# Shifted value rows by an on-chip copy, and the third head's keys in two loads

## The diff under test

The DRAM tensor of all value rows is gone. Once tile k is made, its rows 0 to n-2 are copied from on-chip memory to rows 1 to n-1 of its place, and its last row to row 0 of the next tile's place, by a second DMA. The last value rows of the two query groups are stored to a small DRAM tensor. The subtraction in place waits for all copies that read the tile. Tile k's copy is issued when tile k is made, where the read-back stood one tile later. The keys of head 2 are loaded in two pieces: columns 0 to 1679 behind value tile 14, the last 384 in the old place. Some semaphores are shared to make room.

```diff
@@ -849,7 +849,8 @@
     pe_unit, act_unit, added = sem("pe_unit"), sem("act_unit"), sem("added")
     mid_ready, counted = sem("mid_ready"), sem("counted")
     dve_step, sel_ready, sel_st = sem("dve_step"), sem("sel_ready"), sem("sel_st")
-    v_st = [sem(f"v_st{i}") for i in range(2)]
+    row_in = [sem(f"row_in{i}") for i in range(PREVIOUS)]
+    vlast_st = sem("vlast_st")
     previous_in = [sem(f"previous_in{i}") for i in range(PREVIOUS)]
     v_zero, v_done, row_read = sem("v_zero"), sem("v_done"), sem("row_read")
     meta_zeroed = sem("meta_zeroed")
@@ -884,20 +885,37 @@
 
     def previous_values(sp, k):
 
-        if k == 0:
-            sp.wait_ge(v_zero, 1)
         if k >= PREVIOUS:
             sp.wait_ge(v_done, k - PREVIOUS + 1)
-        if k < PREVIOUS:
-            sp.wait_ge(v_st[k % 2], 16 * ((PREVIOUS + 2 - k % 2) // 2))
-        else:
-            sp.wait_ge(v_st[k % 2], 16 * (k // 2 + 1))
-        c0, n = key_tile(k)
-        a = 1 if k == 0 else 0
-        sp.dma_start(previous_place(k)[a:n], scr["v_c"][c0 + a - 1:c0 + n - 1, :]).then_inc(previous_in[k % PREVIOUS], 16)
+        rows, place = value_place(plain, w_raw, k), previous_place(k)
+        n = key_tile(k)[1]
+        sp.dma_start(place[1:n].rearrange("p (k n) -> p k n", k=4), rows[0:n - 1]).then_inc(previous_in[k % PREVIOUS], 16)
+
+    def last_row(sp, k):
+
+        if k + 1 >= PREVIOUS:
+            sp.wait_ge(v_done, k + 2 - PREVIOUS)
+        n = key_tile(k)[1]
+        sp.dma_start(previous_place(k + 1)[0:1].rearrange("p (k n) -> p k n", k=4),
+                     value_place(plain, w_raw, k)[n - 1:n]).then_inc(row_in[k % PREVIOUS], 16)
+
+    def last_values(sp, g):
+
+        k = group_keys(g) // P
+        n = key_tile(k)[1]
+        sp.dma_start(scr["v_last"][g:g + 1].rearrange("a (k n) -> a k n", k=4), value_place(plain, w_raw, k)[n - 1:n]).then_inc(vlast_st, 16)
 
     def difference(pool, k):
         pool.wait_ge(previous_in[k % PREVIOUS], 16 * (k // PREVIOUS + 1))
+        if k == 0:
+            pool.wait_ge(v_zero, 1)
+        else:
+            pool.wait_ge(row_in[(k - 1) % PREVIOUS], 16 * ((k - 1) // PREVIOUS + 1))
+        if k < TILES - 1:
+            pool.wait_ge(row_in[k % PREVIOUS], 16 * (k // PREVIOUS + 1))
+        for g in range(GROUPS):
+            if k == group_keys(g) // P:
+                pool.wait_ge(vlast_st, 16 * (g + 1))
         v = value_place(plain, w_raw, k)
         previous = previous_place(k)[0:key_tile(k)[1]].rearrange("p (k n) -> p k n", k=4)
         nc.gpsimd.tensor_tensor(v, previous, v, ALU.subtract).then_inc(v_done, 1)
@@ -930,6 +948,7 @@
             for m in range(1, HEADS // 2):
                 load_query_pair(sp, scr["q_c"][1], early_in["queries"][1][m], m, early_in["q_in"][1][m])
         elif k == 14:
+            load_stick_keys(sp, scr, 2, h_hi[:, 2, :], early_in["kc_in"][2], 0, key_tile(k)[0])
             for m in (1, 2):
                 load_query_pair(sp, scr["q_c"][0], early_in["queries"][0][m], m, early_in["q_in"][0][m])
 
@@ -943,16 +962,15 @@
                 dst = scr["k_c"][part, 2 * m:2 * m + 2, :, c0:c0 + n].rearrange("k d n -> (k d) n")
                 sp.dma_start(dst, stage[:, u % STAGES, part, 0:n]).then_inc(stored[u % STAGES], 16)
             return
-        c0, n = key_tile(c)
-        if c == PREVIOUS_FROM:
-            for k in range(PREVIOUS):
+        if c == TILES - 1:
+            sp.wait_ge(vlast_st, 16)
+        if c in [group_keys(g) // P for g in range(GROUPS)]:
+            last_values(sp, int(c == TILES - 1))
+        if c >= PREVIOUS_FROM:
+            for k in {PREVIOUS_FROM: range(PREVIOUS), PREVIOUS_FROM + 1: range(PREVIOUS, c + 1)}.get(c, (c, )):
                 previous_values(sp, k)
-        elif c == PREVIOUS_FROM + 1:
-            previous_values(sp, PREVIOUS)
-        sp.dma_start(scr["v_c"][c0:c0 + n, :].rearrange("p (k n) -> p k n", k=4),
-                     value_place(plain, w_raw, c)).then_inc(v_st[c % 2], 16)
-        if c > PREVIOUS_FROM:
-            previous_values(sp, c - 1)
+                if k < TILES - 1:
+                    last_row(sp, k)
         load_early(sp, c)
 
     def product(pe, u, part):
@@ -1231,8 +1249,6 @@
 
     def late_store(sp, n):
         store(sp, len(prods) - LATE + n)
-        if n == LATE - 1:
-            previous_values(sp, TILES - 1)
 
     def wait_scores_taken(engine):
 
@@ -1256,8 +1272,7 @@
 
     def wait_values_stored(engine):
 
-        for i in range(2):
-            engine.wait_ge(v_st[i], 16 * ((TILES + 1 - i) // 2))
+        engine.wait_ge(vlast_st, 16 * GROUPS)
 
     return block, ps, Seam(late_product, late_high_part, late_store, late_difference, wait_scores_taken, wait_choice_made, wait_keys_stored,
                            wait_products_taken, wait_products_made, wait_differences, wait_values_stored)
@@ -1316,10 +1331,10 @@
         return [g for g, (_, tiles) in enumerate(self.groups) if tiles == ("out", c)][0]
 
 
-def load_stick_keys(sp, scr, h, place, signal):
+def load_stick_keys(sp, scr, h, place, signal, a=0, b=NKEY):
 
     for part in range(2):
-        sp.dma_start(place[DH * part:DH * part + DH, :].bitcast(F32), scr["k_c"][part, h]).then_inc(signal, 16)
+        sp.dma_start(place[DH * part:DH * part + DH, a:b].bitcast(F32), scr["k_c"][part, h, :, a:b]).then_inc(signal, 16)
 
 
 def values_place(plain, key_raw, k, h):
@@ -1416,11 +1431,10 @@
         for n in range(LATE):
             seam.late_store(sp, n)
         load_query_pair(sp, scr["q_c"][0], queries[0][3], 3, q_in[0][3])
-        load_stick_keys(sp, scr, 2, kc[2], kc_in[2])
+        load_stick_keys(sp, scr, 2, kc[2], kc_in[2], key_tile(14)[0])
         seam.wait_values_stored(sp)
         for g in range(GROUPS):
-            last = group_keys(g) - 1
-            sp.dma_start(v_last[:, g, :], scr["v_c"][last, :].rearrange("(m p) -> p m", p=P),
+            sp.dma_start(v_last[:, g, :], scr["v_last"][g].rearrange("(m p) -> p m", p=P),
                          allow_slow_non_contiguous=True).then_inc(vlast_in, 16)
         sp.dma_start(gate[:], scr["gate"][:, :, 8:12, :].rearrange("g p c q -> p g c q")).then_inc(gate_in, 16)
         for h in range(3, HEADS):
@@ -1466,8 +1480,8 @@
                 pe.wait_ge(act_unit, u - SLOTS + 1)
             else:
                 seam.wait_scores_taken(pe)
-            pe.wait_ge(kc_in[h], 32)
-            pe.wait_ge(q_in[g][h // 2], 32)
+            pe.wait_ge(kc_in[h], 64 if h == 2 else 32)
+            pe.wait_ge(q_in[g][h // 2], early_in["q_count"][g][h // 2])
             for half, a, b in halves(c0, c1):
                 for part in range(2):
                     ins = nc.tensor.matmul(slot(u)[:, half, :], queries[g][h // 2][:, part, h % 2, :], kc[h][:, a:b], start=part == 0, stop=part == 1)
@@ -2264,7 +2278,7 @@
     scr["v_b"] = dram("v_b", (OWN_KEYS, KV_B * DH))
     scr["c"] = dram("c", (2, P, NKEY))
     scr["k_c"] = dram("k_c", (2, HEADS, DH, NKEY))
-    scr["v_c"] = dram("v_c", (NKEY, HEADS * DH))
+    scr["v_last"] = dram("v_last", (GROUPS, HEADS * DH))
     scr["gate"] = dram("gate", (GROUPS, P, 12, P))
     scr["sel"] = dram("sel", (GROUPS, P, NKEY), BF16)
     return scr
@@ -2321,10 +2335,12 @@
 
         with ExitStack() as both:
             places = shared_places(nc, both)
+            query_sems = [both.enter_context(nc.semaphore(f"q_in{i}")) for i in range(5)]
             early_in = {
                 "queries": [pair_places(h_hi[:, 0, 0:2 * HEADS * P], False),
                             pair_places(qi[:].rearrange("p t h q -> p (t h q)"), True)],
-                "q_in": [[both.enter_context(nc.semaphore(f"q_in{g}_{m}")) for m in range(HEADS // 2)] for g in range(GROUPS)],
+                "q_in": [[query_sems[i] for i in order] for order in ((0, 1, 1, 2), (3, 4, 4, 4))],
+                "q_count": [[32, 64, 64, 32], [32, 96, 96, 96]],
                 "kc_in": [both.enter_context(nc.semaphore(f"kc_in{h}")) for h in range(HEADS)],
                 "hidden": key_raw[:, KT // 2:, :].rearrange("p k n -> p (k n)").bitcast(BF16),
                 "hidden_in": both.enter_context(nc.semaphore("hidden_in"))}
```

## The computation

```python
z = jnp.einsum('bqhd,bshd->bhqs', qb, k).astype(jnp.float32) * D_HEAD ** -0.5
causal = (pos[None, :] < qpos[:, None])[None, None]
sp = jnp.where(causal, jax.nn.softplus(z), 0.0)
tail = lax.cumsum(sp, axis=3, reverse=True)
a = jnp.exp(jnp.where(causal, z - tail, -jnp.inf))
return jnp.einsum('bhqs,bshd->bqhd', a.astype(v.dtype), v)
...
y = jnp.concatenate([y_a.reshape(b, lp, W_A) * jax.nn.silu(g_a),
                     y_b.reshape(b, lp, W_B) * jax.nn.silu(g_b),
                     y_c.reshape(b, lp, W_C) * jax.nn.silu(g_c)], axis=-1)
return x + jnp.einsum('bte,ed->btd', y, w_out).astype(x.dtype)
```

## Where the time went without the edit

| | |
|---|---|
| time, median of 3 runs | 718.29 us (716.76 to 720.07) |
| the profiled execution | 720.42 us, span of its slowest core 718.7 us |
| spans of the 8 cores | 704.7 to 718.7 us |
| TensorE busy | 632.4 us (88%) |
| VectorE busy | 422.0 us (59%) |
| ScalarE busy | 344.5 us (48%) |
| GpSimd busy | 79.5 us (11%) |
| read from DRAM, written | 66.18 MB, 22.50 MB |
| mean granted clock of TensorE, cores | 0.953 to 0.964 |

### One profiled run, no edit

One profiled execution on the slowest core, in us unless ns is written; L12 is line 12 of the kernel. 1 busy time (PEld: TensorE's weight loads), 2 busy tenths in 40 slices (PEclk: granted clock), 3 DMA queues, 4 the chain that ended last, 5 costly groups with the idle time before them and its releaser, 6 DMA issues. The chain is left out here.

```text
span 718.7 us, 11557 instructions; the slowest of 8 cores (704.7 to 718.7 us)
## 1 busy us (share of the span) xinstructions
PE 632.4 (88%) x4427; PEld 563.5 (78%) x4427; DVE 422.0 (59%) x707; ACT 344.5 (48%) x657; POOL 79.5 (11%) x49
## 2 busy tenths in 40 slices
PE   2877998997777999999999999799978989998695
PEld 1876998997766899999688888677766879887584
DVE  4562564547734735799999937286754535343443
ACT  4442563646644644144443125366655847556241
POOL 0000000000001220101204414120040410000000
PEclk9988998999986999999999999899999999999898
DMA  8999675614232272223225885999600200000351
GB/s 217 257 218 249 191 202 183 192 54 151 83 96 66 59 182 102 77 96 100 78 70 157 212 194 145 217 234 272 146 29 0 89 30 2 2 1 1 130 193 59
DMA packets 92789, 90.50 MB, mean 126 GB/s; under 512 B 8927, under 2 KB 82063, under 8 KB 91326
## 3 DMA queue, kind: packets, MB, share of 16 engines
q1 hardware_dynamic: 92734, 89.76, 45.0%
HBM read 66.18 MB, written 22.50 MB: 123 GB/s over the span
## 5 line engine op out<-in xcount | busy, mean ns | idle before, releaser
L465 PE MATMUL p_ps<-h_hi 128*128 128x256 f32 (+1 forms) x240 | 72.8, 303 | 13.8 <-DVE p_stage L669 6.5
L465 PE MATMUL p_ps<-h_lo,h_hi 128*128 128x256 f32 (+1 forms) x240 | 70.9, 295 | 0.0
L465 PE MATMUL p_ps<-h_hi,h_lo 128*128 128x256 f32 (+1 forms) x240 | 70.2, 292 | 0.0
L1583 DVE TENSOR_TENSOR_SCAN m_rem<-m_rem,key_raw 128x1024 f32<-128x1024 f32 x16 | 36.6, 2287 | 45.4 <-ACT m_rem L1536 45.4
L465 PEld LDWEIGHTS p_ps<-h_hi 128*128 128x128 f32 x240 | 48.0, 200 | 15.6 <-issue 12.3
L980 PE MATMUL b_ps<-h_hi,m_w_hi 128*128 128x416 f32 (+1 forms) x160 | 56.5, 353 | 0.4 <-DVE m_stage L1206 0.4
L1159 DVE TENSOR_SCALAR_CACHE_REDUCE plain_ki<-plain_first_keys,b_mids 128x2064 f16<-128x2064 f32 x24 | 56.5, 2355 | 0.0
L980 PE MATMUL b_ps<-h_lo,m_w_hi 128*128 128x416 f32 (+1 forms) x160 | 56.3, 352 | 0.0
L980 PE MATMUL b_ps<-h_hi,m_w_lo 128*128 128x416 f32 (+1 forms) x160 | 56.2, 352 | 0.0
L980 PE MATMUL b_ps<-m_w_hi,h_hi 128*128 128x512 f32 (+1 forms) x136 | 53.4, 392 | 1.3 <-DVE m_stage L1206 1.3
L980 PE MATMUL b_ps<-m_w_lo,h_hi 128*128 128x512 f32 (+1 forms) x136 | 53.9, 397 | 0.0
(11 more groups left out here) (255 smaller groups left out, 1521.5 us busy)
## 6 DMA issues: line engine op xcount, KB each, us to landing
p_xt<-in_x SPq DMA_DIRECT2D x16, 512.0 KB, 6.6
plain_h_hi<-in_w_own SPq DMA_DIRECT2D x15, 512.0 KB, 6.5
plain_h_lo<-in_w_own SPq DMA_DIRECT2D x15, 512.0 KB, 6.9
s_k_c<-m_stage SPq DMA_DIRECT2D x32, 208.0 KB, 2.3
h_hi<-s_k_c SPq DMA_DIRECT2D x12, 516.0 KB, 16.8
key_raw<-in_w_key SPq DMA_DIRECT2D x8, 512.0 KB, 4.7
s_v_c<-plain_h_lo SPq DMA_DIRECT2D x16, 256.0 KB, 2.7
plain_h_lo<-s_v_c SPq DMA_DIRECT2D x16, 256.0 KB, 3.5
```

The costliest lines, as they stand in the source:

```text
L465: ins = nc.tensor.matmul(out, w, h, start=k == 0 and j == 0, stop=k == KT - 1 and j == 2)
L1583: nc.vector.tensor_tensor_scan(upper[:, ::-1], upper[:, ::-1], hidden[:, ::-1], 1.0, ALU.mult, ALU.max).then_inc(upper_done, 1)
```

## Measured

| | before | after |
|---|---|---|
| time, median of 4 runs | 718.75 us (716.76 to 720.07) | 877.37 us (874.17 to 880.23) |
| the profiled execution | 720.42 us | 875.92 us |
| its slowest core's span | 718.7 us | 874.1 us |
| TensorE busy | 632.4 us | 636.5 us |
| read from DRAM, written | 66.18 MB, 22.50 MB | 61.96 MB, 18.27 MB |

A forecast was written before the change was run, and what follows sets the result against it. TensorE was taken to bound the kernel between value products and sweep; 5.1 us of pause and about 2 us of slow matmuls, less returning VectorE waits, gave 6.3 us: from 718.3 to 712.0 us, range 708.5 to 716.0 us.

The forecast's parts named there:

- the copies, their one-row companions and GpSimd's subtractions lie off the path: Between value products and stick-breaking sweep: TensorE has no wait for these, so they were given no cost.
- The way to the other side: Strongest rival: small copies queue ahead of last key columns or last subtraction; pause stays, few microseconds more, 721 us.
- The value traffic: Value rows' traffic halves with the change; no separate gain in time was given for it.
- The pause of 5.10 us: TensorE idle until 457.43 us before the third head's first scores, read as waiting for its late-issued keys; 5.1 us.
- the gain of 6.3 us: Pause of 5.1 us plus about 2 us of slow matmuls, part returning as VectorE waits: 5 to 7 us.
- the milder one: Rival: fourth head's keys become the wait, scores wanted near 458 us; about 3 us come back, 715 us.
- the slow matmuls: Matmuls around the pause, at granted clock 0.84, cost about 2 us, 0.9 us of it eight transposes behind it.

## Looking back

### Why the prediction was wrong

The change replaced a round trip of value rows through DRAM by an on-chip copy shifted by one row, and loaded most of the third head's keys earlier. The prediction was 712.0 us, 6 us faster than the 718 us of before; 877.37 us was measured, 22% slower.

The main cause: **the shifted copy has 127 rows, and a DMA of 127 rows ran on one of the 16 DMA engines.** The kernel before read back 128 rows, in a median of 3.5 us. The copy of 127 kept the busy share of the 16 DMA engines at 0.07, about 1/16, at 20 to 22 GB/s, which is 12.4 us for 254 KB; the first was issued at 379.3 us and had landed at 394.6 us. The copy cut into 112 and 15 rows, with nothing else changed, took the kernel from 877 to 716.39 us. The other way round, the kernel before with its DRAM read-back cut into 127 rows and one rose from 718 to 847.99 us. So the row count is the cause, and neither the on-chip path nor the shift nor the one-row copies. By the Trainium skill, DMA: Bandwidth & Descriptors, section "Why a DMA increments its semaphore by 16 and not by 1", the number of engines is the largest one up to 16 that divides the outermost dimension of both sides, with 127 partitions as an example of one engine. The traces agree at two counts: 127 rows gave a share of 0.07, and 124 rows, which by that rule go over four engines, gave 0.26 in the kernel with the copies cut into 124 and 3 rows.

**The step that failed: "the copies, their one-row companions and GpSimd's subtractions lie off the path, as TensorE has no wait for them there".** It was true of the read-backs of before, and was carried over to copies that the prediction gives no duration at all. Two things put them on the path. A copy took 12.4 us, and TensorE makes a tile in 5.6 us. And the sync engine could not issue past it: the next issue took 11.5 us, even where it waits for no semaphore. All loads of keys and queries stand in that one queue behind the copies, so the first head's keys were issued at 495 us instead of 402 us. TensorE stood 80.2 us for them, 34.0 us for the second head's, 17.4 us for a bank that hung on GpSimd's order, and 23.7 us for the third head's, where it had stood 5.1 us before. That is 150.3 us of new idle time, of 155.4 us between the two spans. Once issued, the first head's keys held TensorE only 8.3 us more, so the late issue is what cost. No run issued the copies from another engine, which would show how much of the loss the held issues make and how much the late subtractions.

**The way to the other side was named and its price was far off.** The prediction saw copies queueing ahead of the last key columns or the last subtraction, and said 721 us. The queueing was the real mechanism. It was priced at the present pause and a few microseconds more, while it acts on all 16 tiles of 128 rows: 16 times 12.4 us is 198 us, against 16 times 5.6 us, 90 us, of TensorE's work beside it. With the loads between them, 224 us went from the issue of the first such copy to that of the third head's last key columns.

**The value traffic did halve, as said, and no gain from it shows.** Reads from DRAM fell from 66.18 to 61.96 MB and writes from 22.50 to 18.27 MB, and a copy on chip of as many bytes as one of the two took their place. With the copies cut into 112 and 15 rows, the kernel stood at a ratio of 0.9976 to the one before (interval 0.9952 to 1.0, so no gain is clear), and with the key loads alone and the old round trip at 0.9968 (0.9941 to 0.9994); the intervals overlap.

**The pause of 5.10 us ahead of the third head's scores was read rightly as a wait for its keys, and the gain of 6.3 us was mis-sized.** With only the key loads changed it shrank to 2.51 us, and the kernel gained 1.8 us by the medians. With the copies cut into 112 and 15 as well, it was 0.93 us. But the fourth head's keys became the wait: 2.13 us in the one, 4.13 us in the other. That rival was in the prediction, as the milder one, with about 3 us to come back (its 1032 KB at 211 GB/s take 5.0 us, not 4.9). The loads stand in one queue, and moving the first ahead leaves the next as the wait: with the copies cut, the fourth head's scores started at 455.80 us, 10.7 us after the issue of its keys at 445.05 us, and the DMA share was 1.01 from 450 us on. There the slow matmuls did not go either; they moved behind the new pause, where eight transposes again took 1.91 us.

### What to carry to other kernels

When a tile is cut or shifted by one, look at the outermost dimension of every DMA that results, on both sides: 128 rows less one is 127, and the transfer may fall from 16 engines to one. Cut it into a part whose row count 16 divides and a small rest, and look for a DMA share that sits at a sixteenth or a quarter. A transfer that nobody waits for can still be the most expensive one of the kernel if other loads are issued behind it on the same engine, so price each new transfer by its own duration before putting it off the path. And before a late load is moved ahead, see when the next one lands: the pause gives back no more than that.

### What the runs showed of the hardware

- The issue behind a slow transfer waits until most of it is done. Behind 127 rows on one engine the next issue took 11.5 us (10.2 to 10.7 us for a pair through DRAM, with a quarter as many runs), and in the first six copies what it issued began to land when about 85 of the 508 packets ahead were still to go; with copies cut into 124 and 3 rows a pair of issues took about 3 us, and with 112 and 15 rows 1.6 us. What in the queue fills up wasn't tried.
- A single DMA engine moved 20 to 22 GB/s on chip in runs of 512 bytes, and 25 GB/s in the kernel whose read-backs from DRAM were in runs of 2 KB.
- The number of engines went by a divisor of the row count, not by multiples of 16: a share of 0.26 for 124 rows. The closing packets of 4 bytes, read as one an engine, numbered 1 for 127 rows, 7 for 124 and 3, and 31 for 112 and 15. Cut into 124 and 3 rows the kernel still took 747.70 us in one run, and 727 to 735 us on the die whose clock was not lower, so four engines were not enough for it.
